# Attention of a conformer-attention trunk: four rounds of two key heads side by side in place of eight rounds of one

## The edit

The eight rounds become four, one for each block of queries and pair of key heads. The four heads of a key head lie flat, 332 rows of heads and queries in three tiles of 111 rows (the last row is padding), in place of four tiles of 83. Each tile has two score matmuls, one for each key head of the pair, on partitions 0 to 63 and 64 to 127 and into two banks. The two matmuls with the values of a pair go to the two halves of the partitions of one bank. Slopes and sinks become columns in a table. The distance table has a row for each of the 111 rows and each tile (111 x 2040 in place of 83 x 680 values), lies in memory that the feed-forward block used before, and is loaded by the queue of the weights after the feed-forward block. The padding is zeroed by GpSimd. Scores of the second round start after the seventh query tile, their last tile after the eighth. Half of the steps of the first two output tiles come ahead of the last round's values. The low halves of two pieces of the output projection move from VectorE to GpSimd. Helpers below are cut to what differs.

```diff
+ROWS = -(-GROUP * QT // 3)
+SPANS = [(j * ROWS, min(ROWS, GROUP * QT - j * ROWS)) for j in range(3)]
...
-    return p < 2 or p >= B_O and p % 2 == 1
+    return p < 2 or p >= B_O + RING and p % 2 == 1
...
-    dist_dram = nc.dram_tensor("distance", [QT, 2, KEYS], F32, kind="ExternalInput").ap()
+    dist_dram = nc.dram_tensor("distance", [ROWS, 2, 3, KEYS], F32, kind="ExternalInput").ap()
...
-            qT = sb("q_t", [P, KT, NQ], where=a)
+            qT = sb("q_t", [P, 2, 2, 3 * ROWS], where=a)
+            dist = sb("dist_sb", [ROWS, 2, 3, KEYS], where=a)
             kT = sb("k_t", [P, 2, T], where=a)
             vT = sb("v_t", [P, 2, T], where=a)
             V = sb("v_rows", [KCH, 6, NKV * HD], where=a)
-            probs = sb("probs", [QT, 3, GROUP, KEYS + 1], where=a)
-            probs_T = sb("probs_t", [KCH, 2, 3, GROUP * QT], where=a)
+            probs = sb("probs", [ROWS, 3, 6, KEYS + 1], where=a)
+            probs_T = sb("probs_t", [KCH, 2, 6, GROUP * QT], where=a)
...
-        TURN_IN, TURN_OUT, TURN_PROBS = (4, 5), (6, 7), (4, 5, 3)
+        TURN_IN, TURN_OUT, TURN_PROBS = (4, 5), (6, 7), (5, 3, 6)
+        SCORE_BANKS, HEADS_BANK = ((0, 1), (2, 4)), 7
...
+        PAIRS = [(i, rr) for rr in range(2) for i in range(2)]
+        NPAIRS = len(PAIRS)
...
+                if p == B_K + 6:
+                    sp.wait_ge(w_used, B_K)
+                    sp.dma_start(dist[:], dist_dram).then_inc(dist_landed, 16)
...
+            lows(B_K + LEAD, B_V + LEAD)
             pool.wait_ge(sink_negated, 1)
-            for gi, (i, rr, s) in enumerate(GROUPS):
-
-                if gi >= 3:
-                    pool.wait_ge(probs_turned, 3 * (gi - 2))
-                h = head_of(rr, s, 0)
-                pool.tensor_copy(probs[:, gi % 3, :, KEYS], sink_neg[0:QT, h:h + GROUP]).then_inc(sink_set, 1)
+            pool.wait_ge(w_used, B_K)
+            pool.memset(qT[:, :, :, GROUP * QT:], 0.0).then_inc(q_padded, 1)
+            for n in range(3):
+                sink_columns(n)
+            lows(B_V + LEAD, B_O + LEAD)
+            for k in range(KT):
+                if k == 4:
+                    sink_columns(3)
                 for part in range(3):
-                    residual(2, gi, part)
+                    residual(2, k, part)
...
-            def scores(gi):
-                i, rr, s = GROUPS[gi]
-                rows = slice(s * HD, (s + 1) * HD)
-                pe.wait_ge(kv_kept, 4)
-                for r in range(GROUP):
-                    e = GROUP * gi + r
-                    pe.wait_ge(q_kept, GROUP * rr + r + 1)
-                    if e >= 3:
-                        pe.wait_ge(score_kept, e - 2)
-                    pe.matmul(bank[e % 3][0:QT, 0:KEYS], qT[rows, GROUP * rr + r, QT * i:QT * (i + 1)],
-                              kT[rows, rr, 1 + QT * i:1 + QT * i + KEYS], start=True, stop=True
-                              ).then_inc(score_done, 1)
-
-            def turn_probs(gi):
-                pe.wait_ge(probs_ready, gi + 1)
-                for j, (c0, m) in enumerate(CHUNKS):
-                    u = 3 * gi + j
-                    if u >= 3:
-                        pe.wait_ge(probs_T_kept, u - 2)
-                    for r in range(GROUP):
-                        mm = pe.transpose(bank[TURN_PROBS[j]][0:m, QT * r:QT * (r + 1)],
-                                          probs[:, gi % 3, r, c0:c0 + m], ident[0:QT, 0:QT])
-                    mm.then_inc(probs_turned, 1)
-
-            def weigh_values(gi):
-                i, rr, s = GROUPS[gi]
-                kv = 2 * rr + s
-                if gi >= 2:
-                    pe.wait_ge(att_lo, gi - 1)
-                for j, (c0, m) in enumerate(CHUNKS):
-                    pe.wait_ge(probs_T_kept, 3 * gi + j + 1)
-                    mm = pe.matmul(bank[TURN_OUT[gi % 2]][s * HD:(s + 1) * HD, 0:GROUP * QT],
-                                   V[0:m, 3 * i + j, kv * HD:(kv + 1) * HD], probs_T[0:m, gi % 2, j, :],
+            def scores(n, j):
+
+                i, rr = PAIRS[n]
+                f0, m = SPANS[j][0], ROWS
+                u = 3 * n + j
+                if u == 0:
+                    pe.wait_ge(kv_kept, 9)
+                    pe.wait_ge(q_padded, 1)
+                pe.wait_ge(q_kept, GROUP * (rr + 1))
+                if u >= 2:
+                    pe.wait_ge(score_kept, 2 * (u - 1))
+                for s in range(2):
+                    rows = slice(s * HD, (s + 1) * HD)
+                    mm = pe.matmul(bank[SCORE_BANKS[u % 2][s]][0:m, 0:KEYS], qT[rows, i, rr, f0:f0 + m],
+                                   kT[rows, rr, 1 + QT * i:1 + QT * i + KEYS], start=True, stop=True)
+                mm.then_inc(score_done, 1)
+
+            def turn_probs(n, j, s):
+
+                u, (c0, m) = 6 * n + 2 * j + s, CHUNKS[j]
+                if j == 0 and s == 0:
+                    pe.wait_ge(probs_ready, n + 1)
+                if u >= 3:
+                    pe.wait_ge(probs_T_kept, u - 2)
+                for f0, rows in SPANS:
+                    mm = pe.transpose(bank[TURN_PROBS[u % 3]][0:m, f0:f0 + rows],
+                                      probs[0:rows, n % 3, 3 * s + f0 // ROWS, c0:c0 + m], ident[0:rows, 0:rows])
+                mm.then_inc(probs_turned, 1)
+
+            def weigh_values(n, j):
+
+                i, rr = PAIRS[n]
+                m = CHUNKS[j][1]
+                if n >= 1 and j == 0:
+                    pe.wait_ge(att_lo, n)
+                pe.wait_ge(probs_T_kept, 6 * n + 2 * j + 2)
+                for s in range(2):
+                    kv = 2 * rr + s
+                    mm = pe.matmul(bank[HEADS_BANK][s * HD:(s + 1) * HD, 0:GROUP * QT],
+                                   V[0:m, 3 * i + j, kv * HD:(kv + 1) * HD], probs_T[0:m, n % 2, 2 * j + s, :],
                                    start=j == 0, stop=j == 2)
-                mm.then_inc(av_done, 1)
+                if j == 2:
+                    mm.then_inc(av_done, 1)
 
...
-                if c >= KT - 3 and c < KT - 1:
-                    scores(c - (KT - 3))
+                if c == 4:
+                    for j in range(3):
+                        scores(0, j)
+                if c == 6:
+                    scores(1, 0)
+                    scores(1, 1)
+            scores(1, 2)
             pe.wait_ge(kv_kept, 10)
-            stay_warm(WARM_IN_SOFTMAX, TURN_IN[0])
-            for gi in range(NG):
-                turn_probs(gi)
-                if gi + 2 < NG:
-                    scores(gi + 2)
-                weigh_values(gi)
-            step = first_tiles(G_O, B_O, NQ, x_at(0, NQ), None, lambda k: (att_lo, 6 + 2 * (k // GROUP)))
-            for k in range(KT):
+            stay_warm(WARM_IN_SOFTMAX, TURN_PROBS[0])
+            step = first_tiles(G_O, B_O, NQ, x_at(0, NQ), None, lambda k: (att_lo, 2 + 2 * (k // GROUP)))
+            for n in range(NPAIRS):
+                for j in range(3):
+                    turn_probs(n, j, 0)
+                    turn_probs(n, j, 1)
+                    if n + 2 < NPAIRS:
+                        scores(n + 2, j)
+                if n == NPAIRS - 1:
+                    for k in range(GROUP):
+                        step(k)
+                for j in range(3):
+                    weigh_values(n, j)
+            for k in range(GROUP, KT):
...
+            def exponents(n):
+                act.wait_ge(sink_set, n + 1)
+                for e in range(6):
+                    j, s = e // 2, e % 2
+                    row, at = probs[:, n % 3, 3 * s + j, :], slice(3 * s + j, 3 * s + j + 1)
+                    act.wait_ge(score_kept, 6 * n + e + 1)
+                    act.activation(row, row, ACT.Exp, scale=-1.0, bias=nmax[:, n % 3, at],
+                                   accum_out=ssum[:, n % 3, at]).then_inc(exp_ready, 1)
+
+            def heads_high(n):
+                i, rr = PAIRS[n]
+                act.wait_ge(av_done, n + 1)
+                act.activation(XH[:, GROUP * rr:GROUP * (rr + 1), QT * i:QT * (i + 1)],
+                               bank[HEADS_BANK][:, 0:GROUP * QT].rearrange("p (r t) -> p r t", t=QT),
+                               ACT.Copy).then_inc(att_hi, 1)
+
+            for c in range(KT):
                 high(B_Q + c + LEAD)
                 if c == 0:
                     load_table(ACT.Exp)
                 q_half(c)
+                if c == 5:
+                    exponents(0)
                 for ch in range(2 * c - 2, 2 * c) if 1 <= c <= 3 else ():
                     m = CHUNKS[ch % 3][1]
                     act.wait_ge(v_turned, ch + 1)
                     act.activation(V[0:m, ch, :], bank[TURN_IN[ch % 2]][0:m, 0:NKV * HD], ACT.Copy).then_inc(kv_kept, 1)
 
-            def exponents(gi):
-                act.wait_ge(sink_set, gi + 1)
-                for r in range(GROUP):
-                    row = probs[:, gi % 3, r, :]
-                    act.wait_ge(score_kept, GROUP * gi + r + 1)
```

(184 more changed lines are left out.)

## The program it belongs to

```python
def windowed_gqa(x, w_q, w_kv, w_o, sink):
    ...
    scores = jnp.einsum('bnqgrd,bnkgd->bngrqk', q, kb,
                        preferred_element_type=jnp.float32) * (HEAD_DIM ** -0.5)
    ...
    scores = jnp.where(valid[None, :, None, None],
                       scores - slopes[None, None, :, :, None, None]
                       * dist[None, :, None, None].astype(jnp.float32),
                       NEG_BIG)
    sink_l = sink.astype(jnp.float32).reshape(N_KV_HEADS, GROUP)[None, None, :, :, None, None]
    m = jnp.maximum(jnp.max(scores, -1, keepdims=True), sink_l)
    p = jnp.exp(scores - m)
    probs = (p / (jnp.sum(p, -1, keepdims=True) + jnp.exp(sink_l - m))).astype(x.dtype)
    out = jnp.einsum('bngrqk,bnkgd->bnqgrd', probs, vb)
    return out.reshape(B, S, N_HEADS * HEAD_DIM) @ w_o
```

## Baseline

| what | before |
|---|---|
| median of 3 runs | 779.56 us |
| the profiled execution: its time, span of its slowest core | 783.69 us, 781.6 us |
| spans of the 8 cores | 767.8 to 781.6 us |
| PE, DVE, ACT, POOL busy, share of the span | 97%, 68%, 53%, 58% |
| DMA, mean over the span | 122 GB/s |
| distance table: one issue on GpSimd's queue | 220.5 KB, 10.9 us to landing |

### One profiled run, no edit

One profiled execution on the slowest core, in us unless ns is written; L12 is line 12 of the kernel. 1 busy time (PEld: TensorE's weight loads), 2 busy tenths in 40 slices (PEclk: granted clock), 3 DMA queues, 4 the chain that ended last, 5 costly groups with the idle time before them and its releaser, 6 DMA issues. The chain is left out here.

```text
span 781.6 us, 11488 instructions; the slowest of 8 cores (767.8 to 781.6 us)
## 1 busy us (share of the span) xinstructions
PE 756.0 (97%) x4150; PEld 671.4 (86%) x4150; DVE 529.4 (68%) x1097; ACT 413.9 (53%) x738; POOL 450.9 (58%) x300
## 2 busy tenths in 40 slices
PE   6999999899999999999999999999999899999996
PEld 3878776499999999999999999997557799999994
DVE  3468999673798898888862121375685678888564
ACT  4556777633345444545443232234576578887552
POOL 1488996484597787644536545368122465564641
PEclk8999999999999999999999999998799999999999
DMA  9411121033243333334314333335001558878771
GB/s 262 148 55 54 55 87 49 28 107 110 81 135 109 114 129 108 108 108 113 119 53 148 122 101 126 110 108 189 28 1 40 178 160 249 251 236 241 216 212 35
DMA packets 28200, 95.40 MB, mean 122 GB/s; under 512 B 3158, under 2 KB 5206, under 8 KB 28144
## 3 DMA queue, kind: packets, MB, share of 16 engines
q1 hardware_dynamic: 27936, 93.78, 38.5%
q0 software_dynamic: 208, 0.90, 0.4%
HBM read 93.98 MB, written 0.68 MB: 121 GB/s over the span
## 5 line engine op out<-in xcount | busy, mean ns | idle before, releaser
L391 POOL TENSOR_TENSOR w_lo<-raw_pieces,w_hi 128x1024 fp32r<-128x1024 f32 x138 | 326.6, 2371 | 235.2 <-ACT w_hi L843 234.7
L843 ACT ACTIVATE w_hi<-raw_pieces 128x1024 fp32r<-128x1024 f32 (+1 forms) x178 | 183.7, 1036 | 99.2 <-PE bank L540 55.2
L538 PE MATMUL bank<-x_hi_lo,w_hi 128*128 128x426 f32 (+1 forms) x456 | 165.2, 362 | 0.0
L539 PE MATMUL bank<-x_hi_lo,w_hi 128*128 128x426 f32 (+1 forms) x456 | 163.8, 359 | 0.0
L540 PE MATMUL bank<-x_hi_lo,w_lo 128*128 128x426 f32 (+1 forms) x456 | 163.7, 359 | 0.0
L543 PE MATMUL bank<-x_hi_lo,w_hi 128*128 128x332 f32 (+1 forms) x413 | 117.1, 355 | 0.3 <-POOL x_hi_lo L444 0.3
L544 PE MATMUL bank<-x_hi_lo,w_lo 128*128 128x166 f32 (+1 forms) x413 | 100.8, 244 | 0.0
L538 PEld LDWEIGHTS bank<-x_hi_lo,w_hi 128*128 128x128 f32 x456 | 85.8, 188 | 5.2 <-issue 1.4
L540 PEld LDWEIGHTS bank<-x_hi_lo,w_lo 128*128 128x128 f32 x456 | 85.9, 188 | 4.5
L539 PEld LDWEIGHTS bank<-x_hi_lo,w_hi 128*128 128x128 f32 x456 | 85.9, 188 | 3.9
L1143 DVE TENSOR_TENSOR w_lo<-raw_pieces,w_hi 128x1024 fp32r<-128x1024 f32 (+1 forms) x40 | 59.3, 1482 | 36.1 <-ACT w_hi L843 36.1
(11 more groups left out here) (157 smaller groups left out, 1385.3 us busy)
## 6 DMA issues: line engine op xcount, KB each, us to landing
raw_pieces<-pieces SPq DMA_DIRECT2D x162, 512.0 KB, 4.2
raw_pieces<-pieces SPq DMA_DIRECT2D x16, 384.0 KB, 3.8
x_now<-x_t SPq DMA_DIRECT2D x8, 227.0 KB, 11.0
y_t<-x_now SPq DMA_DIRECT2D x8, 83.0 KB, 3.3
tables_sb<-tables POOLq DMA_DIRECT2D x1, 428.5 KB, 10.4
mask_sb<-token_mask POOLq DMA_DIRECT2D x1, 227.0 KB, 8.3
dist_sb<-distance POOLq DMA_DIRECT2D x1, 220.5 KB, 10.9
```

Source lines behind the costliest of these rows:

```text
L391: pool.tensor_tensor(WL[:, p % RING, 0:n], raw[:, p % RAW, 0:n], WH[:, p % RING, 0:n].bitcast(F32), ALU.subtract).then_inc(w_lo[False], 1)
L538: pe.matmul(out, wh, x[:, 0], start=first, stop=False)
L539: pe.matmul(out, wh, x[:, 1], start=False, stop=False)
L843: act.activation(WH[:, p % RING, 0:n], raw[:, p % RAW, 0:n], ACT.Copy).then_inc(w_hi, 1)
```

## Forecast, written ahead of the run

TensorE was taken to bound the kernel where the change acts. Rounds of 41.9 us become about 32 (3 of start, four rounds of 7 to 8, the last two without scores), so 779.6 less 10 is 770 us, range 762 to 777.

## On the chip

New time over old: 0.989, so faster.

| what | before | after |
|---|---|---|
| median of 4 runs each, side by side | 780.22 us (779.41 to 782.64) | 772.09 us (771.51 to 772.35) |
| ratio, with its 95% interval | | 0.989 (0.9866 to 0.9914) |
| the profiled execution: time, span of its slowest core | 783.69, 781.6 us | 771.51, 769.6 us |
| spans of the 8 cores | 767.8 to 781.6 us | 767.7 to 769.6 us |
| middle one of all core spans | 775.2 us (27 executions) | 768.3 us (4 executions) |

The change saves 8.1 us, 1.1%. The last line takes the span of every core in all executions of a kernel in this study and gives their median. It leaves out executions in which one die ran slow or the time was over 1.5% above the fastest, as the ratios do; medians of times count all executions.

What follows compares the result with a forecast made beforehand.

Steps and rivals of the forecast that it cites:

- The rounds are shorter by the halves working together: Score and value matmuls of a head pair: array halves work at the same time, so scores and values halve.
- 6.5 to 8 us a round: Forecast length of a new round, pairs being broken up by transposes; two old rounds are 10.6 us.
- pairs one after the other (9.7 us): New round if a pair's two heads go serially on TensorE: scores 3.8, transposes 2.1, values 3.8 us.
- full overlap (5.9 us): New round if both array halves work at the same time: scores and values halve, PE needs 5.9 us.
- The start of the rounds costs about 3 us: Before the rounds: round two's last score tile waits until VectorE finishes the last query tile, about 3 us.
- The moved low halves fall where GpSimd has room: Low halves moved to GpSimd, like the larger distance table, fall where GpSimd and DMA have room; no size given.
- The half clock stays: TensorE's clock of 0.50 at 544 to 548 us, after a 1.39 us wait before 540.52, will stay.
- The sum, 10 us: Whole kernel: 41.9 us of rounds become about 32, so 779.6 less 10 is 770 us.
- One after the other, 777 us: Case of serial heads: rounds take some 38 us, two more score matmuls lie among query tiles; 777 us.
- 783 with the half clock in longer rounds: Strongest way to slower: serial heads, and waits between longer rounds bring the half clock into them; 783 us, slower 0.06.

## Afterwards

### Why the prediction was right, and where it was right by luck

The forecast was 770 us (762 to 777); measured were 772.09 us against 780.22. The main cause is that the matmuls of two key heads, one on each half of TensorE's array, run at the same time. With both put on one half and all else as it is, the kernel took 785.20 us, 1.0043 times the time before (1.0014 to 1.0072), and the middle one of all core spans went from 768.3 to 776.2 us, where the kernel before has 775.2. With the values alone on one half it took 775.37 us.

The gain stands against cores whose clock falls. Before, a core with a mean granted clock of 0.995 or more (24 cores in 27 executions) had a median span of 768.5 us, no longer than the 768.3 us after. What the side-by-side matmuls save on such a core, the longer start of the rounds takes back almost whole; from the first scores to the output block it is 57.3 us before (core 2, at full clock) and 55.4 after (core 0, which has its half clock partly in a wait).

- **The rounds are shorter by the halves working together.** The prediction took 6.5 to 8 us a round, between the bound of pairs one after the other (9.7 us) and that of full overlap (5.9 us). The mechanism was right, the term too large. Twelve records of values take 1.90 us after where six took 1.89 before, and a pair of score matmuls takes 0.83 us alone, 1.39 with both on one half. The four rounds took 24.3 us without the 2.3 us of output steps now inside them, not 28 to 29. The two rounds that still make scores took 6.8 and 8.8 us, as forecast; the last two make none and took 4.8 and 3.9, but the sum charged them 7 to 8 as well. The Trainium skill, TensorEngine Tiling (Array Packing), section Tiling Modes, has different tiles of the array multiplying in parallel; the traces agree, with the numbers above.
- **The start of the rounds costs about 3 us.** This term was mis-sized: from the end of the last query tile to the first transposes it was 12.5 us, with 8.56 us of standing still. The prediction saw that the last scores of round two wait for VectorE's last query tile, but not that the change puts the division of round one ahead of it. With the division moved behind the bias that TensorE waits for, this wait was 3.33 us and the time 769.99 us.
- **The moved low halves fall where GpSimd has room.** This step failed. The low halves of two weight pieces, given to GpSimd, fall on VectorE's division of round one: six tiles took 4.83 us while GpSimd made low halves during most of it, 1.93 us while GpSimd was idle, and 3.01 us with the low halves of the two pieces given back to VectorE. In the time it was worth nothing that could be seen: given back, they cost VectorE 1.21 us in the same queue, and one execution took 771.72 us. The Trainium skill, SBUF — State Buffer, section Who interferes with whom, says that VectorE in some forms of tensor_scalar and GpSimd take turns at one pair of ports, each blocking the other for whole instructions. By that rule the division loses what GpSimd's instruction still has to run, and the trace agrees: of the six one took 2,469 ns, where a usual one took 396.
- **The half clock stays.** Right only in part. Before, TensorE's clock was halved (1.2 of 2.4 GHz) from about 540 to 554 us or later on seven of eight cores, over query tiles and scores. After, it is halved from about 551.5 to 562 us on the slowest core, and half of that falls into the wait; five other cores have 3 to 4 us more of it near 540 us. From first scores to the end of the last query tile the slowest core so took 12.3 us in place of 17.4, although a wait of 2.00 us stands where one of 1.39 stood. The one core that kept its clock before took 12.3 us there too, so these 5.1 us are clock and not work. This gain was not in the sum. It does not stand alone as a cause: with nothing side by side the half clock near 540 us was short or absent too, and the gain was gone.
- **The sum, 10 us.** It came to 8.1 us (12.0 between the two profiled spans) because the errors cancel. Between the two profiled cores the rounds gave 16.3 us (40.6 to 24.3; 1.6 of them are a second, short half clock in the rounds before) where 12 to 13 were forecast, the query stage gave 5.1 where nothing was, and the start took back 11.3 where 3 were. That the errors cancel is luck.
- **One after the other, 777 us, and 783 with the half clock in longer rounds.** Not what happened. With nothing side by side the time was 785.20 us, near the second number, but not for its reasons. The forecast had 38 us of rounds, again with scores in the last two; its own 9.7 us a round, less 3.8 us of scores in each of these two, gives 31.2, and the run shows 30.8 (core 3, output steps left out). The start took 12.5 us there and not 3. On one core of eight the half clock did stretch over a whole round, as forecast: it had 0.50 for over 20 us and took 783.0 us.

Not shown is what the fewer and fuller instructions are worth. On VectorE the bias takes 628 ns for 111 rows and 567 for 83, on ScalarE an exponent 570 and 568, six of them in place of eight. With nothing side by side none of this reached the end.

### What to carry to other kernels

Two small matmuls can share TensorE if they use different halves of its array and are issued next to each other. Here the operands of the scores lie on partitions 0 to 63 and 64 to 127, and so do the results of the values. The count of records beside their duration shows it. When a stage shrinks on one engine, look at once at the queue of the engine that feeds it: here TensorE stood still for 8.56 us with an elementwise pass ahead of the one awaited, and moving one line cut that to 3.33, with 2.14 us more of waiting for that pass itself. And where the metric is the slowest of eight cores, read every core's clock: a change can help the middle core and harm the time, as matmuls that filled the 1.39 us wait of the kernel before did (middle core 773.0 us for 775.2, time 1.005 times that before).

### What the runs showed of the hardware that was not expected

- **Matmuls whose results go to the two halves of the partitions overlap even when they are not issued in turns.** With the six value matmuls issued by head, three for one and then three for the other, twelve records took 2.51 us, against 1.90 in turns and 3.57 all on one half. In that trace the second head's first record starts at 578.8 us, while the first head's last (of its chunk of 112 rows) starts at 579.7. The records of that line in flight from 579.80 to 579.82 us are of both kinds, the first head's last chunk and the second head's earlier ones:

```profile
L830 PE MATMUL bank<-probs_t,v_rows x4: 440/442/444, 579.4 to 579.7; 112*64 112x332 f32 x2, 114*64 114x332 f32 x2
```
- **The same wait has brought the half clock or not.** In the kernel before, the 1.39 us wait was followed by a clock of 0.50 on seven cores and of 1.00 on one, core 2, in the same execution. In the kernel after, a wait of 2.00 us at the same place left the clock at 1.00 on three cores (0, 2 and 6); on the other five it fell, for 3 to 4 us only. During the wait of 8.56 us (8.14 to 8.56 by core) it fell to 0.50 on all eight.
- **A half clock can last longer than the 13 to 17 us of the kernel before.** With the wait of the kernel before filled, one core of eight had 0.50 through a stretch of 20 us in which PE was busy throughout (20.00 of 20.00 us), and took 786.9 us where the others took 772.2 to 775.3. With nothing side by side one core of eight had 0.50 for over 20 us as well (783.0 us against 772.6 to 777.7). In the profiled execution of the kernel after, all cores lie within 1.9 us. What decides it stays open.
